# A two-layer hybrid block on one core: the order of work at program begin

## What was changed

ScalarE does a small copy as soon as the first constants are in. The first half of the first weight unit comes as two quarters, with a semaphore for each. On ScalarE and VectorE the row tiles and the weight pieces take turns one by one, and x 6 and 7 come after both halves of the second unit. The squares, the variance and the scaling of the memory rows move behind the second rows' x 0 to 5, but stay ahead of their x 6 and 7. TensorE gets ten matmuls of 128 x 256 whose result nothing reads, between the first six transposes and the first product.

```diff
@@ sync
-    half = UNIT // 2
-    sp.dma_start(raw[0][:, 0:half], weights[0][:, 0:half]).then_inc(s_first, 16)
+    quarter, half = UNIT // 4, UNIT // 2
+    sp.dma_start(raw[0][:, 0:quarter], weights[0][:, 0:quarter]).then_inc(s_first, 16)
+    sp.dma_start(raw[0][:, quarter:half], weights[0][:, quarter:half]).then_inc(s_second, 16)
     sp.dma_start(raw[0][:, half:], weights[0][:, half:]).then_inc(sem[raw_in[0]], 16)
-    sp.dma_start(raw[1][:, 0:half], weights[1][:, 0:half]).then_inc(s_second, 16)
+    sp.dma_start(raw[1][:, 0:half], weights[1][:, 0:half]).then_inc(s_third, 16)
@@ scalar, ffn_first
-    split(*ffn_unit(f, "a", 1))
-    fill_hi_of(3 * f, 1, range(4))
-    fill_hi_of(3 * f, 1, (4, 5))
+    if l > 0 or f > 0:
+        split(*ffn_unit(f, "a", 1))
+    fill_hi_of(3 * f, 1, range(6))
     h_square(3 * f, 1)
     load_gain(3 * f)
+    if l == 0 and f == 0:
+        act.wait_ge(s_mem, 16)
+        for t in range(TT):
+            i = a.activation((mix_out, qk_a)[t][:, 0:D], mem3[:, t], ACT.Square, accum_out=ss[N_QM][:, t:t + 1])
+        i.then_inc(b_ss, 1)
+        split(*ffn_unit(f, "a", 1))
     tanh_of(f, 0, 0)
     fill_hi_of(3 * f, 1, (6, 7))
@@ scalar, program begin
+    act.wait_ge(s_con0, 16)
+    a.activation(st[:, 0:1], ident[:, 0:1], ACT.Copy)
     act.wait_ge(x_in[0], 32)
-    fill_hi_of(0, 0, range(2))
+    fill_hi_of(0, 0, range(1))
     for q in range(4):
-        act.wait_ge(*((s_first, 16) if q < 2 else E.at(raw_in[0], 16)))
+        act.wait_ge(*((s_first, 16), (s_second, 16), E.at(raw_in[0], 16), E.at(raw_in[0], 16))[q])
         ...
-        if q % 2:
-            fill_hi_of(0, 0, range(q + 1, q + 3))
+        fill_hi_of(0, 0, range(q + 1, q + 2))
+    fill_hi_of(0, 0, range(5, 6))
     for q in range(2):
         ...
-        if q == 0:
-            fill_hi_of(0, 0, range(6, KT))
+    fill_hi_of(0, 0, range(6, KT))
     h_square(0, 0)
     a.activation(dt_, pcol[:, C_LDT:C_LDT + PAIRS], ACT.Exp).then_inc(sem["dt_done"], 1)
-    act.wait_ge(s_mem, 16)
-    for t in range(TT):
-        i = a.activation((mix_out, qk_a)[t][:, 0:D], mem3[:, t], ACT.Square, accum_out=ss[N_QM][:, t:t + 1])
-    i.then_inc(b_ss, 1)
@@ vector, ffn_first
     fill_lo_of(E.at, 3 * f, 1, range(6))
+    if l == 0 and f == 0:
+        dve.wait_ge(b_ss, 1)
+        v.tensor_scalar(ss[N_QM], ss[N_QM], 1.0 / D, EPS, ALU.mult, ALU.add).then_inc(b_var, 1)
     split(*ffn_unit(f, "a", 1))
+    if l == 0 and f == 0:
+        dve.wait_ge(b_rstd, 1)
+        for t in range(TT):
+            v.tensor_scalar(mem3[:, t], mem3[:, t], rstd[N_QM][:, t:t + 1], None, ALU.mult).then_inc(b_xn, 1)
     fill_lo_of(E.at, 3 * f, 1, (6, 7))
@@ vector, program begin: the same turns as on ScalarE, and
-    dve.wait_ge(b_ss, 1)
-    v.tensor_scalar(ss[N_QM], ss[N_QM], 1.0 / D, EPS, ALU.mult, ALU.add).then_inc(b_var, 1)
-    dve.wait_ge(b_rstd, 1)
-    for t in range(TT):
-        v.tensor_scalar(mem3[:, t], mem3[:, t], rstd[N_QM][:, t:t + 1], None, ALU.mult).then_inc(b_xn, 1)
@@ tensor, gate_up_first
     keep_clock(7, 2)
     rows_of(p, 0, range(6))
+    if l == 0 and f == 0:
+        keep_clock(2, 10)
     pe.wait_ge(*E.at("hid_done", 2 * f * FU - 1))
     gate_up_tile(f, a_, 0, 0, fill)
```

More of the change, by code:

```diff
@@ L327, in program @@
         s_second = ctx.enter_context(nc.semaphore("second_params_in"))
+        s_third = ctx.enter_context(nc.semaphore("third_params_in"))
         out_stored = ctx.enter_context(nc.semaphore("out_stored"))
@@ L763, in _ @@
                 if l == 0:
+                    act.wait_ge(s_con0, 16)
+                    a.activation(st[:, 0:1], ident[:, 0:1], ACT.Copy)
                     act.wait_ge(x_in[0], 32)
-                    fill_hi_of(0, 0, range(2))
+                    fill_hi_of(0, 0, range(1))
                     for q in range(4):
-                        act.wait_ge(*((s_first, 16) if q < 2 else E.at(raw_in[0], 16)))
+                        act.wait_ge(*((s_first, 16), (s_second, 16), E.at(raw_in[0], 16), E.at(raw_in[0], 16))[q])
                         c_ = slice(q * UNIT // 4, (q + 1) * UNIT // 4)
                         a.activation(w_hi[0][:, c_], raw[0][:, c_], ACT.Copy).then_inc(sem[hi_done[0]], 1)
-                        if q % 2:
-                            fill_hi_of(0, 0, range(q + 1, q + 3))
+                        fill_hi_of(0, 0, range(q + 1, q + 2))
+                    fill_hi_of(0, 0, range(5, 6))
                     for q in range(2):
-                        act.wait_ge(*((s_second, 16) if q < 1 else E.at(raw_in[1], 16)))
+                        act.wait_ge(*((s_third, 16) if q < 1 else E.at(raw_in[1], 16)))
                         c_ = slice(q * UNIT // 2, (q + 1) * UNIT // 2)
                         a.activation(w_hi[1][:, c_], raw[1][:, c_], ACT.Copy).then_inc(sem[hi_done[1]], 1)
-                        if q == 0:
-                            fill_hi_of(0, 0, range(6, KT))
+                    fill_hi_of(0, 0, range(6, KT))
                     h_square(0, 0)
                     a.activation(dt_, pcol[:, C_LDT:C_LDT + PAIRS], ACT.Exp).then_inc(sem["dt_done"], 1)
-                    act.wait_ge(s_mem, 16)
-                    for t in range(TT):
-                        i = a.activation((mix_out, qk_a)[t][:, 0:D], mem3[:, t], ACT.Square, accum_out=ss[N_QM][:, t:t + 1])
-                    i.then_inc(b_ss, 1)
                 else:
@@ L1255, in _ @@
                 if l == 0:
-                    fill_lo_of(E.at, 0, 0, range(2))
+                    fill_lo_of(E.at, 0, 0, range(1))
                     for q in range(4):
@@ L1260, in _ @@
                         tt(w_lo[0][:, c_], raw[0][:, c_], w_f[0][:, c_], ALU.subtract).then_inc(sem[split_done[0]], 1)
-                        if q % 2:
-                            fill_lo_of(E.at, 0, 0, range(q + 1, q + 3))
+                        fill_lo_of(E.at, 0, 0, range(q + 1, q + 2))
+                    fill_lo_of(E.at, 0, 0, range(5, 6))
                     for q in range(2):
@@ L1266, in _ @@
                         tt(w_lo[1][:, c_], raw[1][:, c_], w_f[1][:, c_], ALU.subtract).then_inc(sem[split_done[1]], 1)
-                        if q == 0:
-                            fill_lo_of(E.at, 0, 0, range(6, KT))
-                    dve.wait_ge(b_ss, 1)
-                    v.tensor_scalar(ss[N_QM], ss[N_QM], 1.0 / D, EPS, ALU.mult, ALU.add).then_inc(b_var, 1)
-                    dve.wait_ge(b_rstd, 1)
-                    for t in range(TT):
-                        v.tensor_scalar(mem3[:, t], mem3[:, t], rstd[N_QM][:, t:t + 1], None, ALU.mult).then_inc(b_xn, 1)
+                    fill_lo_of(E.at, 0, 0, range(6, KT))
                 ffn_first(0)
```

## The computation

```python
def _rmsnorm(x, g):
    y = x * rsqrt(mean(x * x, axis=-1, keepdims=True) + 1e-6)
    return y * g

def _swiglu(x, w_gate, w_up, w_down):          # 1024 -> 2816 -> 1024
    return (silu(x @ w_gate) * (x @ w_up)) @ w_down

for l in range(2):
    u = _rmsnorm(h, ffn1_pre_g[l])
    h = h + 0.5 * _rmsnorm(_swiglu(u, gate, up, down), ffn1_post_g[l])
    u = _rmsnorm(h, mix_pre_g[l])
    h = h + _rmsnorm(_token_mixing(u, ...), mix_post_g[l])
    u = _rmsnorm(h, xa_pre_g[l])
    h = h + _rmsnorm(_cross_attention(u, _rmsnorm(mem, xa_mem_g[l]), ...), xa_post_g[l])
    u = _rmsnorm(h, ffn2_pre_g[l])
    h = h + 0.5 * _rmsnorm(_swiglu(u, ...), ffn2_post_g[l])
```

## Baseline

| | us |
|---|---|
| measured time, median of 3 runs (lowest, highest) | 1346.63 (1345.43, 1349.98) |
| the profiled execution's own time | 1346.32 |
| its span | 1344.5 |
| TensorE matmul busy (share of span) | 1302.5 (97%) |
| VectorE, ScalarE, GpSimd busy | 824.1, 664.8, 239.1 |
| ScalarE: one w_hi of 128x1024, one square of 128x1024 | 1.05, 1.05 and 0.20 for the sum's read |
| ScalarE: one w_hi of 128x512 | 0.58 (two in 1.15) |
| ScalarE: six x_hi of 128x128 | 1.64 |
| VectorE: one w_lo of 128x1024, six x_lo of 128x128 | 1.2, 1.63 |
| first half of the first weight unit: issued, used | 2.12, 9.33 |

### One profiled run, no edit

How to read it: one execution, slowest core, us unless ns; L and a number is a source line. 1 busy time by engine, 2 the same in 40 slices (tenths; PEclk the granted TensorE clock), 3 DMA queues, 4 the chain that set the end, 5 groups by cost and what they waited for, 6 DMA issues and landing times.

```text
span 1344.5 us, 19574 instructions
## 1 busy us (share of the span) xinstructions
PE 1302.5 (97%) x7348; PEld 1128.1 (84%) x7348; DVE 824.1 (61%) x1141; ACT 664.8 (49%) x1084; POOL 239.1 (18%) x250
## 2 busy tenths in 40 slices
PE   4999999999999999999999999999999999999998
PEld 3888788999997988888878878889899888788886
DVE  3566956765555656555576578567654665755554
ACT  4546446454445555444464555453644554644443
POOL 0436921000000100000036088020000020100000
PEclk7999999999989999999999999999999999999999
DMA  6754464333522436555545546442253243655551
GB/s 252 271 187 170 174 219 142 126 106 129 201 99 96 171 126 256 187 187 187 187 167 196 185 160 215 161 168 95 97 218 126 88 182 123 225 188 187 187 187 63
DMA packets 32590, 224.81 MB, mean 167 GB/s; under 512 B 3600, under 2 KB 4112, under 8 KB 6672
## 3 DMA queue, kind: packets, MB, share of 16 engines
q1 hardware_dynamic: 30224, 211.37, 44.1%
q10 hardware_dynamic: 2304, 12.58, 2.6%
HBM read 221.84 MB, written 2.10 MB: 167 GB/s over the span
## 4 chain that ended last, share of the span: by engine, by line
PE 91%; ACT 3%; issue 2%; DVE 2%; POOL 1%; DMA 1%; SPq 0%; ACTq 0%; POOLq 0%; DVEq 0%
PE PS L1661 86%; PE PS L1787 1%; DVE w_lo L1124 1%; PE PS L1954 1%; POOL st L513 1%; DMA raw<-in_weights 1%; ACT work L944 0%; ACT x_hi L704 0%; ACT w_hi L664 0%; ACT x_hi L711 0%; ACT work L696 0%; DVE h L1127 0%; PE PS L2058 0%; PE PS L1736 0%; PE PS L2187 0%
## 5 line engine op out<-in xcount | busy, mean ns | idle before, releaser
L1124 DVE TENSOR_TENSOR w_lo<-raw,w_hi 128x1024 fp32r<-128x1024 f32 (+3 forms) x382 | 485.4, 1315 | 218.3 <-ACT w_hi L664 214.8
L664 ACT ACTIVATE w_hi<-raw 128x1024 fp32r<-128x1024 f32 (+2 forms) x372 | 369.3, 1043 | 220.9 <-PE PS L1661 201.4
L1661 PE MATMUL PS<-w_hi,x_hi 128*128 128x512 f32 (+4 forms) x1248 | 459.0, 368 | 18.4 <-DVE x_lo L1127 10.6
L1661 PE MATMUL PS<-w_lo,x_hi 128*128 128x512 f32 (+4 forms) x1248 | 448.3, 359 | 0.0
L1661 PE MATMUL PS<-w_hi,x_lo 128*128 128x512 f32 (+4 forms) x1248 | 441.1, 360 | 0.0
L1661 PEld LDWEIGHTS PS<-w_hi,x_hi 128*128 128x128 f32 x1248 | 239.5, 192 | 54.6 <-issue 16.5
L1661 PEld LDWEIGHTS PS<-w_hi,x_lo 128*128 128x128 f32 x1248 | 238.8, 191 | 35.5
L1661 PEld LDWEIGHTS PS<-w_lo,x_hi 128*128 128x128 f32 x1248 | 239.8, 192 | 32.8 <-issue 0.5
L513 POOL TENSOR_SCALAR st<-st 128x1 f32<-128x1 f32 x32 | 25.5, 798 | 635.3 <-ACT proj L687 571.2
L1661 PE MATMUL PS<-w_hi,hid_hi 128*128 128x512 f32 x320 | 124.9, 390 | 0.0
L1661 PE MATMUL PS<-w_lo,hid_hi 128*128 128x512 f32 x320 | 124.5, 389 | 0.0
(11 more groups left out here) (268 smaller groups left out, 1371.0 us busy)
## 6 DMA issues: line engine op xcount, KB each, us to landing
raw<-in_weights SPq DMA_DIRECT2D x196, 1024.0 KB, 4.8
pmat<-in_mats ACTq DMA_DIRECT2D x3, 1664.0 KB, 7.9
gain<-in_post ACTq DMA_DIRECT2D x8, 512.0 KB, 3.7
raw<-in_weights SPq DMA_DIRECT2D x4, 512.0 KB, 8.4
zone<-mem_scratch ACTq DMA_DIRECT2D x2, 1024.0 KB, 4.9
h<-in_x SPq DMA_DIRECT2D x2, 512.0 KB, 6.8
zone<-in_mem SPq DMA_DIRECT2D x1, 1024.0 KB, 11.6
mem_scratch<-zone ACTq DMA_DIRECT2D x1, 1024.0 KB, 10.1
```

What stands on the lines that cost most here:

```text
L664: a.activation(o[:, c_], i[:, c_], ACT.Copy).then_inc(sem[hi_done[s]], 1)
L1124: return v.tensor_tensor(o, x_, y_, op)
L1661: return t_.matmul(o, a_, b_, start=first, stop=last)
```

## Expected

The prediction took TensorE, busy 97% of the span, to bound the kernel, so time saved at program begin reaches the end. The base of 1346.63 us less a saving of 5.5 to 6 us gave 1340.8 us, range 1338.0 to 1343.8.

## Timing with the edit

New time over old: 0.9955, so close to no change.

The changed kernel took 1343.81 us (median of 13 runs, 1335.51 to 1345.31) against 1349.98 us for the kernel before (13 runs, 1344.62 to 1352.12). The ratio is 0.9955 with a 95% interval of 0.994 to 0.997, so it is faster, by about 6.1 us (0.0045 of 1349.98; the interval gives 4 to 8 us). The first three of those 13 runs of the kernel before are the ones whose median was 1346.63; with the other ten the median is 3.35 us higher.

The account below looks back on a forecast made before the run.

Parts of the forecast that it names:

- the size of the saving: Program begin: memory transposes end near 33.5 to 34, against 39.5; 5.5 to 6 us saved, 7.5 if the clock stays up.
- The give-back: Before the second rows' last two k tiles: TensorE waits some 5 us from 23.5, and its clock probably falls again.
- its own terms: Work ahead of x_lo 6 and 7: row square 1.3, memory squares 2.3, split 2.3, memory multiplications 1.4; about 20.0 to 28.7.
- The ten unread matmuls: Before the first product: they hold TensorE from 7.0 to about 12.2; first gate tile at full clock, ending near 15.0, not 16.05.
- the base: Time of the kernel before, from which the forecast subtracted the saving: 1346.63 us, the median of its first three runs.
- the doubt about the clock behind the new wait: After the new wait from 23.5: the clock probably falls; 5.5 to 6 us saved, 7.5 if it stays up.

Follow-up runs that it names:

- run 42: Not a label, but a count: the unchanged kernel before, run 42 more times in two later comparisons; medians 1348.38 and 1345.03 us.

## Review

### Why the prediction had the saving about right and the time wrong

**The direction and the size of the saving were right.** The prediction said that the sixteen transposes of the memory rows, which end just as the second pair of gate and up units starts, would end near 33.5 to 34 us instead of 39.5, and that the kernel would be 5.5 to 6 us faster. They ended at 33.59 against 39.49, and the second pair, the landmark in what follows, started at 33.34 against 39.24: 5.90 us sooner. In 13 runs of each kernel the ratio is 0.9955 (0.994 to 0.997), about 6.1 us. That these two agree to 0.2 us is in part luck, as told below under the base.

**The main cause** is that the memory rows' norm no longer stands between TensorE and the first product of the second rows. Before, VectorE had the scaling of the memory rows ahead of the second rows' x_lo, and TensorE waited 8.22 us for that x_lo; after, that wait is 0.39 us, and 4.28 us are given back later. With only the memory rows moved, and with them ScalarE's split of the third weight unit, the landmark came 2.64 us sooner (36.60). The rest of the change brings the other 3.26 us, but only with the memory rows out of the way. On its own it moved the landmark by 0.27 us and the time by a ratio of 1.0014 (0.9997 to 1.0031), because TensorE's wait for the second rows merely grew from 8.22 to 10.63 us. Some 0.7 of the 3.26 us are the clock: the sixteen memory transposes took 2.90 us with the whole change and 3.56 us with the move alone. The prediction did not say how much of its saving hangs on the one part and how much on the other.

**What held the memory rows back was GpSimd's order**, which neither the prediction nor the change looked at. The prediction said that VectorE had waited for GpSimd, but not for what GpSimd waited. In the kernel before:

```profile
21.31 0.17 DVE L1270 TENSOR_SCALAR st<-st 128x2 f32<-128x2 f32 x1 [1.98 <-ACT qk_a L782]
...
25.94 0.23 POOL L513 TENSOR_SCALAR st<-st 128x1 f32<-128x1 f32 x1 [5.12 <-ACT work L696]
...
27.35 0.71 POOL L527 TENSOR_TENSOR st<-st,con 128x2 f32<-128x2 f32 x1
...
28.10 1.41 DVE L1273 TENSOR_SCALAR zone<-zone,st 128x1024 f32<-128x1024 f32 x2 [6.62 <-POOL st L527]
```

The memory rows' variance was ready at 21.48. GpSimd raised it to the power only at 27.35, since its list has the second rows' sum first, and that waited for ScalarE's square of the second rows, which stands behind the split and six x_hi. An estimate from these rows: with the memory rows' power (0.71) ahead of the second rows' in GpSimd's list, and nothing else changed, the scaling (1.41) would end near 23.7 instead of 29.51. ScalarE's first x_hi of the second rows was there at 23.4, so the first product could start some 5.7 us sooner. That is about what the whole change saved at the landmark, though how much of it would reach the landmark these rows do not say. No run tried it, so it stays an untested rival to the change.

**The give-back was foreseen, by a sum that does not add up.** Some 5 us were predicted ahead of the last two k tiles, with the clock falling again; measured were 4.28 us, then a matmul per 0.43 us until the memory transposes. The prediction reckoned 20.0 to 28.7 for the work ahead of the last x_lo, but its own terms (1.3, 2.3, 2.3 and 1.4) make 7.3 us and not 8.7. It took from 19.72 to 27.56, 7.84 us. Placing x 6 and 7 ahead of the memory rows did not remove the wait: it became 4.58 us ahead of the memory transposes. The landmark then stood 0.75 us sooner, but with TensorE at the lower clock behind it, and at the next load of a gain that kernel was 0.50 us behind (214.62 against 214.12).

**The ten unread matmuls were credited with too much.** The prediction let them raise the clock so that the first tile could run at full speed, and ends it near 15.0; it ended at 14.90. It counted that they hold TensorE until about 12.2 (11.97 measured), but not that the finer pieces would have the first operands ready long before: the first w_lo was done at 9.26. Without the ten matmuls the first product started at 9.45 in one profile and at 8.17 in a second. In one of these two the clock was up without them; in the other it rose only near 12.3, and the first tile still ended near 13.1 against 14.9. The landmark came at 32.48 and at 31.13, against 33.34 with them; up to 0.9 us of this is the clock in the memory transposes, and at the start of those the lead was 0.83 and 1.29 us. The totals (ratio 0.9949 without, 0.9955 with, the intervals overlap) do not separate the two.

**The step that failed is the base.** The predicted 1340.8 us was the first three runs' median, 1346.63, less the saving. In all 13 runs compared with the changed kernel, the kernel before had a median of 1349.98, 3.35 us more, and in two later comparisons 1348.38 and 1345.03. The saving was sized to 0.3 us, and the base was off by ten times that. So the measured 1343.81 us lies above the range's upper end, 1343.8, if only by 0.01. The range covered the doubt about the clock behind the new wait, and nothing for a base whose first three runs already spread from 1345.43 to 1349.98.

**What the spread of the base is made of.** The kernel before was run 42 more times in the two later comparisons. Twenty of these runs took 1342.18 to 1345.76 us, with a mean granted clock of 0.989 to 0.992, and twenty-two took 1348.28 to 1352.70 us, with 0.983 to 0.987; none lies between. A median of such runs depends on how many of each kind it holds. The profiles show part of the difference. From the gain's load ahead of the first layer's mixer to the end, the eight profiled executions fall apart too. Three took 1127.6 to 1127.7 us and had the longer mixer, with the lower clock in it, in the second layer (a granted clock of 0.96 from 868 to 1100). The other five took 1124.5 to 1126.5 us; four of them had it in the first layer (0.95 or 0.96 from 214 to 436), and one had a little of it in both. Two profiles of one and the same kernel (the change without its ten matmuls) fell on different sides, with 1124.64 and 1127.63. The mixers are where the difference lies, together with 1.0 to 1.2 us in the stretch between them. The profile of the kernel before is of the shorter kind and that of the changed kernel of the longer, which is why their spans differ by 2.7 us and not by 5.8. So a profiled pair of the shorter kind would have given about 1340.5 us for the changed kernel (an estimate: 1346.32 less 5.8), close to the predicted 1340.8. What decides the kind is left open, and so are the 2 us or so by which the two groups of runs, some 5 us apart, differ beyond these 3.1.

The page "TensorE: Matmul & The Clock Gate" of the Trainium skill, in Part 1, says that the moment at which the clock rises varies from run to run with the gate's phase. The two profiles of the change without its ten matmuls agree that it varies: a matmul per 0.23 us from 9.75 in one, per 0.43 us until about 12.3 in the other. That the phase is the reason, no run here shows. The page "ScalarE: Activation LUTs" of the Trainium skill, in the section "What ACT_TABLE_LOAD costs", measures about 1283 ns for the load of an activation table (the function values that ScalarE needs before its first operation); the trace agrees, with 1.28 us both at 6.17 before and at 0.72 after, where the small copy pulls it forward. In these two profiles that load is not where the gain came from: ahead of its first w_hi, ScalarE waited for the first weights for another 1.24 us before the change, and 1.42 us after it. The early copy, the quarters and the turns were never run one by one.

### What to carry to other kernels

Find the chain that the bottleneck engine waits for last before speeding up what comes ahead of it: an opening that brought the second rows' transposes 3.6 us forward gave 0.3 us while the memory rows stood in its way; one that brought them 3.0 us forward gave 3.3 us once they did not. Follow that chain through every engine's own order: here the memory rows' sums lay ready for nearly 6 us, from 21.48 to 27.35, behind work on GpSimd that they do not need. Work that is needed much later still has to sit where its whole chain, the transfer and the slow small steps of other engines included, fits under work of the bottleneck engine; moving it by a few instructions moves the wait. Unread matmuls that keep the clock up cost what they delay, so they should end before the first real operands are there; here that cost about 1 us at the next landmark, which the totals do not confirm. A range for an absolute time needs room for the base, not for the change alone: look at the single runs of the base, and at whether they fall into groups.

### What the runs showed of the hardware that was not expected

- The granted clock of a stretch and the pace of its matmuls can disagree. In the run with the memory rows and the split moved alone, the windows give 1.00 for 10:15, while TensorE issued a 512-column matmul every 0.43 us there; before, the same pace came with 0.51.

```profile
10.00:15.00 5.00, 4.54 (x11) 3.65 (x12) 4.42 (x9) 3.16 (x8) 0.00 (x0) 1.00 1.03 413
```

- The length of the idle time did not decide the clock at its end. In two profiles of the change without its ten matmuls, after 2.22 us of it TensorE issued a matmul per 0.23 us, after 0.95 us one per 0.43 us. What does decide it is left open.
- The first quarter of the first weight unit did not land at a fixed time: in the same two profiles the first w_hi started at 8.00 and at 6.71, and the first product, which waits for it through ScalarE and VectorE, at 9.45 and at 8.17.
- Every profiled execution lost time to a lower clock in the two mixers, and at different places: 208.1 and 217.2 us, 215.9 and 207.6, and once 212.5 and 210.6, for the same instructions.
